# Prompt heads of a matrix memory: all chunks loaded at once, decay weights made up front, sums of two kinds in one bank, chunks pipelined by hand

## What was changed

All eight chunks of q, k and v are loaded into buffers of their own at the start. Decay exponents and weights of all chunks are made first, four PSUM banks in rotation, which later hold psN and psU. GpSimd makes `qs` (q times iw) and `wv` (v times wL and the scale of k). q, k and qs are transposed and copied together, so that the sum from the memory can be added to the sum over own tokens in one PSUM bank; `inter` and `tot` go. The loops are unrolled, C has two buffers, and the order of the calls on each engine is interleaved over chunks. Stores go from the SyncE queue.

```diff
@@ buffers
-        qk = sb("qk", [P, 2, 2, HB, DB])
-        va = sb("va", [P, 2, HB, V1])
-        qkT = sb("qkT", [P, 2, HB, P])
+        qk = sb("qk", [P, PT, 2, HB, DB])
+        va, wv = sb("va", [P, PT, HB, V1]), sb("wv", [P, PT, HB, V1])
+        qs, wl = sb("qs", [P, PT, HB, DB]), sb("wl", [P, PT, HB])
+        qkT = sb("qkT", [P, 2, 3, HB, P])
+        dw, sc = sb("dw", [P, PT, HB, P]), sb("sc", [P, 2, HB, P])
+        C = sb("C", [P, 2, HB, V1])
...
+        psT, psS = pb("psT", [P, 3, HB, P]), pb("psS", [P, HB, P])
+        psX = pb("psX", [P, AHEAD, 512])
+        psN, psU = psX[:, 0:2], psX[:, 2:4]
@@ SyncE
+                for c in range(PT):
+                    sp.dma_start(qk[:, c].rearrange("p a h d -> p (a h d)"), z[rows(c), OFF_QB:OFF_QB + 2 * BW]).then_inc(q_in[c], 16)
...
+                    sp.dma_start(va[:, c, :, 0:DB], z[rows(c), OFF_VB:OFF_VB + BW].rearrange("p (h d) -> p h d", h=HB)).then_inc(v_in[c], 16)
+                for c in range(PT):
+                    sp.wait_ge(h_ready, c + 1)
+                    sp.dma_start(h_out[rows(c), :], hb[:, c].rearrange("p h d -> p (h d)")).then_inc(stored, 16)
@@ GpSimd
+                pool.wait_ge(wl_ready, 1)
+                for c in range(PT):
+                    pool.wait_ge(q_in[c], 16)
+                    g.tensor_tensor(qs[:, c], qk[:, c, 0], cols[:, c, 2].unsqueeze(2).to_broadcast([P, HB, DB]), ALU.mult).then_inc(qs_ready, 1)
+                    pool.wait_ge(v_in[c], 16)
+                    g.tensor_tensor(wv[:, c], va[:, c], wl[:, c].unsqueeze(2).to_broadcast([P, HB, V1]), ALU.mult).then_inc(wv_ready, 1)
@@ TensorE
+                def spread(c):
+                    if c >= AHEAD:
+                        pe.wait_ge(args_ready, c - AHEAD + 1)
+                    for h in range(HB):
+                        last = M(psX[:, c % AHEAD, h * P:(h + 1) * P], rowsel[:, h], Mrow[:, rows(c)], start=True, stop=True)
+                    last.then_inc(m_spread, 1)
+                def turn(c):
+                    if c:
+                        pe.wait_ge(copied, c)
+                    pe.wait_ge(q_in[c], 16)
+                    for h in range(HB):
+                        T(psT[:, 0, h], qk[:, c, 0, h], ident)
+                        T(psT[:, 1, h], qk[:, c, 1, h], ident)
+                    pe.wait_ge(qs_ready, c + 1)
+                    for h in range(HB):
+                        last = T(psT[:, 2, h], qs[:, c, h], ident)
+                    last.then_inc(turned, 1)
+                def score(c):
+                    pe.wait_ge(copied, c + 1)
+                    if c:
+                        pe.wait_ge(sc_ready, c)
...
+                def update(c):
+                    pe.wait_ge(wv_ready, c + 1)
+                    if c:
+                        pe.wait_ge(C_ready, c)
...
+                def total(c):
+                    pe.wait_ge(sc_ready, c + 1)
+                    if c:
+                        pe.wait_ge(C_ready, c)
+                        pe.wait_ge(h_ready, c)
+                    pe.wait_ge(v_in[c], 16)
+                    for h in range(HB):
+                        last = M(two(psN, h), sc[:, c % 2, h], va[:, c, h], start=True, stop=c == 0)
+                        if c:
+                            last = M(two(psN, h), qkT[:, c % 2, 2, h], C[:, c % 2, h], start=False, stop=True)
+                    last.then_inc(summed, 1)
+
+                for c in range(PT):
+                    spread(c)
+                turn(0)
+                score(0)
+                turn(1)
+                pe.wait_ge(args_ready, PT)
+                for c in range(PT):
+                    update(c)
+                    if c + 1 < PT:
+                        score(c + 1)
+                    total(c)
+                    if c + 2 < PT:
+                        turn(c + 2)
@@ VectorE (decay, weigh, carry, finish: the steps of before, drain by drain)
+                for c in range(PT):
+                    decay(c)
+                weigh(0)
+                for c in range(PT):
+                    carry(c)
+                    if c + 1 < PT:
+                        weigh(c + 1)
+                    finish(c)
@@ ScalarE
+                for c in range(PT):
+                    act.wait_ge(args_ready, c + 1)
+                    a.activation(dw[:, c], dw[:, c], ACT.Exp, scale=-1.0).then_inc(dw_ready, 1)
+                for c in range(PT):
+                    copy_turned(c)
```

More of the change, by code:

```diff
@@ L1128, in mlstm_prompt @@
     V1 = DB + 1
+    SC = DB ** -0.5
+    AHEAD = 4
     with ExitStack() as ctx:
@@ L1132, in mlstm_prompt @@
         sem = Sems(nc, ctx, tag)
-        qk = sb("qk", [P, 2, 2, HB, DB])
-        va = sb("va", [P, 2, HB, V1])
-        qkT = sb("qkT", [P, 2, HB, P])
[L1136 to L1140, removed]
-        CT = sb("CT", [P, HB, DB])
-        ccol, iwcol, wlcol, emcol, dcol = (sb(n, [P, HB]) for n in ("ccol", "iwcol", "wlcol", "emcol", "dcol"))
@@ L1143, in mlstm_prompt @@
[L1143 to L1151, removed]
@@ L1152, in mlstm_prompt @@
-        args_ready, state_stored = sem("args_ready"), sem("state_stored")
+        qk = sb("qk", [P, PT, 2, HB, DB])
[4 more added lines that the diff above has]
+        C = sb("C", [P, 2, HB, V1])
+        r, hb = sb("r", [P, 2, HB]), sb("hb", [P, PT, HB, DB])
+        CT = sb("CT", [P, HB, DB])
@@ new lines, in mlstm_prompt @@
+        psT, psS = pb("psT", [P, 3, HB, P]), pb("psS", [P, HB, P])
+        psX = pb("psX", [P, AHEAD, 512])
+        psN, psU = psX[:, 0:2], psX[:, 2:4]
+        q_in, v_in = sem("q_in", PT), sem("v_in", PT)
+        ones_set, wl_ready, qs_ready, wv_ready = (sem(n) for n in ("ones_set", "wl_ready", "qs_ready", "wv_ready"))
+        m_spread, args_ready, dw_ready, turned, copied, scored, sc_ready = (
+            sem(n) for n in ("m_spread", "args_ready", "dw_ready", "turned", "copied", "scored", "sc_ready"))
@@ L1153, in mlstm_prompt @@
+        summed, updated, C_ready, h_ready, final, stored = (sem(n) for n in ("summed", "updated", "C_ready", "h_ready", "final", "stored"))
         two = lambda ps, h: ps[:, h // 2, (h % 2) * V1:(h % 2) * V1 + V1]
         all4 = lambda ps: ps[:, :, 0:2 * V1].rearrange("p a (b e) -> p a b e", b=2)
+        pairs = lambda ap: ap.rearrange("p (a b) e -> p a b e", b=2)
+        rows = lambda c: slice(c * P, (c + 1) * P)
         with nc.Block() as block:
@@ L1158, in _ @@
             def _(sp):
[L1159 to L1164, removed]
@@ L1165, in _ @@
-                sp.wait_ge(hb_free, PT + 2)
-                sp.wait_ge(final, 1)
-                sp.dma_start(C_out.rearrange("h e d -> e h d"), CT[:]).then_inc(state_stored, 16)
-                sp.dma_start(n_out.rearrange("h (d o) -> d h o", o=1), C[:, :, DB:V1], allow_slow_non_contiguous=True).then_inc(state_stored, 16)
-                sp.wait_ge(state_stored, 32)
+                for c in range(PT):
+                    sp.dma_start(qk[:, c].rearrange("p a h d -> p (a h d)"), z[rows(c), OFF_QB:OFF_QB + 2 * BW]).then_inc(q_in[c], 16)
+                    if c == 0:
+                        sp.wait_ge(ones_set, 1)
+                    sp.dma_start(va[:, c, :, 0:DB], z[rows(c), OFF_VB:OFF_VB + BW].rearrange("p (h d) -> p h d", h=HB)).then_inc(v_in[c], 16)
@@ new lines, in _ @@
+                for c in range(PT):
+                    sp.wait_ge(h_ready, c + 1)
+                    sp.dma_start(h_out[rows(c), :], hb[:, c].rearrange("p h d -> p (h d)")).then_inc(stored, 16)
+                sp.wait_ge(final, 1)
+                sp.dma_start(C_out.rearrange("h e d -> e h d"), CT[:]).then_inc(stored, 16)
+                sp.dma_start(n_out.rearrange("h (d o) -> d h o", o=1), C[:, PT % 2, :, DB:V1], allow_slow_non_contiguous=True).then_inc(stored, 16)
+                sp.wait_ge(stored, 16 * (PT + 2))
@@ new lines, in _ @@
+            @block.gpsimd
+            def _(pool):
+                g = nc.gpsimd
+                pool.wait_ge(wl_ready, 1)
[4 more added lines that the diff above has]
+                    g.tensor_tensor(wv[:, c], va[:, c], wl[:, c].unsqueeze(2).to_broadcast([P, HB, V1]), ALU.mult).then_inc(wv_ready, 1)
@@ L1171, in _ @@
             @block.tensor
             def _(pe):
[L1173 to L1197, removed]
@@ L1198, in _ @@
-                pe.wait_ge(chunk_done, PT + 2)
+                T, M = nc.tensor.transpose, nc.tensor.matmul
+                def spread(c):
[15 more added lines that the diff above has]
+                    last.then_inc(turned, 1)
@@ new lines, in score @@
+                def score(c):
[3 more added lines that the diff above has]
+                    for h in range(HB):
+                        last = M(psS[:, h], qkT[:, c % 2, 1, h], qkT[:, c % 2, 0, h], start=True, stop=True)
+                    last.then_inc(scored, 1)
+                def update(c):
+                    pe.wait_ge(wv_ready, c + 1)
+                    if c:
+                        pe.wait_ge(C_ready, c)
+                    for h in range(HB):
```

(84 more changed lines are left out.)

## The computation

```python
def step(carry, xs):                       # one chunk; b: batch, h: head, t/s: token
    C, n, m = carry
    qc, kc, vc, ic, fc = xs
    b = jnp.cumsum(fc, axis=-1)
    a = b + m[..., None]
    D = b[..., :, None] - b[..., None, :] + ic[..., None, :]
    D = jnp.where(tri, D, -jnp.inf)
    mt = jnp.maximum(a, jnp.max(D, axis=-1))
    Dw = jnp.exp(D - mt[..., None])        # decay weights
    iw = jnp.exp(a - mt)
    sc = jnp.einsum('bhtd,bhsd->bhts', qc, kc) * Dw
    num = iw[..., None] * jnp.einsum('bhed,bhtd->bhte', C, qc) + jnp.einsum('bhts,bhse->bhte', sc, vc)
    den = iw * jnp.einsum('bhd,bhtd->bht', n, qc) + jnp.sum(sc, axis=-1)
    h = num / jnp.maximum(jnp.abs(den), jnp.exp(-mt))[..., None]
    mL = mt[..., -1]
    wL = jnp.exp(b[..., -1:] - b + ic - mL[..., None])
    dec = jnp.exp(a[..., -1] - mL)
    C = dec[..., None, None] * C + jnp.einsum('bhs,bhse,bhsd->bhed', wL, vc, kc)
    n = dec[..., None] * n + jnp.einsum('bhs,bhsd->bhd', wL, kc)
    return (C, n, mL), h
```

## The kernel as it stood

| | before |
|---|---|
| median of 3 runs (lowest to highest) | 4406.25 us (4404.23 to 4424.24) |
| profiled execution: its own time / its span | 4409.78 us / 4408.2 us |
| TensorE matmul (PE) busy, whole span | 3628.5 us (82%) |
| VectorE (DVE) busy | 1635.3 us (37%) |
| ScalarE (ACT) busy | 918.0 us (21%) |
| GpSimd (POOL) busy | 1359.9 us (31%) |
| granted TensorE clock, mean | 0.881 |
| first instruction of the stage / first of the stage behind it | 897.88 us / 1034.98 us |

### Its profile

How to read it: one execution, slowest core, us unless ns; L and a number is a source line. 1 busy time by engine, 2 the same in 40 slices (tenths; PEclk the granted TensorE clock), 3 DMA queues, 4 the chain that set the end, 5 groups by cost and what they waited for, 6 DMA issues and landing times. The chain is left out here.

```text
span 4408.2 us, 59996 instructions
## 1 busy us (share of the span) xinstructions
PE 3628.5 (82%) x23826; PEld 3254.9 (74%) x23826; DVE 1635.3 (37%) x3163; ACT 918.0 (21%) x2181; POOL 1359.9 (31%) x1005
## 2 busy tenths in 40 slices
PE   3999883564189999999786689999975689999998
PEld 2999773454189999999785555665544589999997
DVE  4720053343533232322633344665643233232232
ACT  2001160021421010001112234554523121010012
POOL 2433111000153333334510023454420353433333
PEclk7999995566599999999897767999988899999999
DMA  3222237022314342331325301000022211111111
GB/s 126 89 92 90 86 104 268 21 62 58 123 51 150 93 144 83 121 104 60 119 84 185 70 15 29 16 15 15 1 99 97 75 38 40 49 43 50 44 45 58
DMA packets 311012, 342.62 MB, mean 78 GB/s; under 512 B 83808, under 2 KB 285376, under 8 KB 305236
## 3 DMA queue, kind: packets, MB, share of 16 engines
q1 hardware_dynamic: 285716, 200.48, 15.3%
q0 software_dynamic: 13648, 77.93, 5.0%
q10 hardware_dynamic: 11376, 60.45, 4.0%
HBM read 286.21 MB, written 106.92 MB: 89 GB/s over the span
## 5 line engine op out<-in xcount | busy, mean ns | idle before, releaser
L579 PE MATMUL ffn_ps<-ffn_x_hi,ffn_w_hi 128*128 128x384 f32 (+1 forms) x2112 | 687.4, 325 | 16.4 <-DVE ffn_x_lo L235 16.4
L579 PE MATMUL ffn_ps<-ffn_x_lo,ffn_w_hi 128*128 128x384 f32 (+1 forms) x2112 | 683.9, 324 | 0.0
L579 PE MATMUL ffn_ps<-ffn_x_hi,ffn_w_lo 128*128 128x384 f32 (+1 forms) x2112 | 682.7, 323 | 0.0
L424 POOL TENSOR_TENSOR ffn_w_hi<-ffn_w,ffn_zero 128x1024 fp32r<-128x1024 f32 (+2 forms) x152 | 253.8, 1670 | 910.8 <-PE ffn_ps L579 903.1
L2320 POOL TENSOR_TENSOR nsa_p_p<-nsa_p_p,nsa_p_w 128x63 f32<-128x63 f32 (+8 forms) x384 | 299.6, 808 | 513.4 <-DVE nsa_p_w L2276 502.1
L579 PEld LDWEIGHTS ffn_ps<-ffn_x_hi,ffn_w_hi 128*128 128x128 f32 x2112 | 398.2, 189 | 18.6 <-issue 18.6
L579 PEld LDWEIGHTS ffn_ps<-ffn_x_hi,ffn_w_lo 128*128 128x128 f32 x2112 | 398.4, 189 | 0.0
L579 PEld LDWEIGHTS ffn_ps<-ffn_x_lo,ffn_w_hi 128*128 128x128 f32 x2112 | 398.3, 189 | 0.0
L579 PE MATMUL ffn_ps<-ffn_h_hi,ffn_w_hi 128*128 128x384 f32 (+1 forms) x1056 | 344.7, 326 | 16.8 <-DVEq L649 16.8
L579 PE MATMUL ffn_ps<-ffn_h_lo,ffn_w_hi 128*128 128x384 f32 (+1 forms) x1056 | 343.4, 325 | 0.0
L579 PE MATMUL ffn_ps<-ffn_h_hi,ffn_w_lo 128*128 128x384 f32 (+1 forms) x1056 | 343.2, 325 | 0.0
(11 more groups left out here) (509 smaller groups left out, 6722.2 us busy)
## 6 DMA issues: line engine op xcount, KB each, us to landing
out<-in_cache_a_kv ACTq DMA_DIRECT2D x16, 2044.0 KB
ffn_w<-in_w_ffn_gate SPq DMA_DIRECT2D x44, 512.0 KB, 3.8
ffn_w<-in_w_ffn_up SPq DMA_DIRECT2D x44, 512.0 KB, 3.8
dil_s_kv<-in_cache_a_kv SPq DMA_DIRECT2D x16, 1024.0 KB, 37.2
dil_s_qb<-qk_ab POOLq DMA_DIRECT2D x24, 512.0 KB, 5.0
ffn_w<-in_w_ffn_down SPq DMA_DIRECT2D x32, 384.0 KB, 3.4
ffn_w<-in_w_ffn_down SPq DMA_DIRECT2D x32, 320.0 KB, 3.1
ab_in_w<-in_w_in_ab POOLq DMA_DIRECT2D x6, 1616.0 KB, 8.2
```

The lines of the kernel that those rows point to most:

```text
L424: g.tensor_tensor(hi, raw, zero.to_broadcast([P, kc * P]), ALU.subtract)
L579: last = nc.tensor.matmul(bank(q)[:, 0:n], x[:, slot, k], y[:, k, c:c + n], start=(k == 0 and m == 0), stop=(k == kc - 1 and m == 2))
```

## On the chip

The kernel now needs 1.3% less time.

| | before | after |
|---|---|---|
| median (lowest to highest, 4 runs each) | 4405.51 us (4404.23 to 4424.24) | 4352.59 us (4347.97 to 4361.09) |
| ratio of the runs, 95% interval | | 0.987 (0.9846 to 0.9893) |
| profiled execution / its span | 4409.78 / 4408.2 us | 4351.66 / 4350.0 us |
| stage: first q load to the first load of the stage behind it | 898.07 to 1034.98: 136.9 us | 894.38 to 971.29: 76.9 us |

The kernel is faster by 1.3%: 52.9 us between the medians, about 57 us by the ratio. Between the two profiles the stage itself is 60.0 us shorter; of the 58.2 us between the spans the stages ahead of it give 3.7 us and those behind it take back 5.5 us. Neither was changed, and with one profile of each these few us aren't explained.

A forecast was written before the change was run, and what follows sets the result against it. TensorE was taken to bound the stage: head about 21 us and loop about 53 us put the closing transposes near 973 us, not 1019.77 us. After an allowance, 42 us off gave 4364 us, 8 times in 10 between 4352 and 4388 us.

The forecast's parts named there:

- What bounds the stage before: Stage before: no engine full, 116.5 us for eight chunks; TensorE idles 32.1 us before transposes, granted clock 0.66 mid-stage.
- TensorE bounds the loop after: Loop after the change: other chunks' work fills TensorE during closing; ScalarE copy about 1.5 us leaves some 0.6 us stall.
- The head: Stage start before the loop: eight decay groups, partly at 2.09 us, transposes, copy, scores, transposes; about 21 us from 898 us.
- A chunk of the loop: TensorE at the high clock: four groups of 1.16 us, twelve transposes about 1.7 us, stall 0.6 us; 6.9 us.
- The sum: Predicted stage time: head about 21 us plus loop about 53 us, closing transposes near 973 us in place of 1019.77 us.
- Some 5 us taken off: Allowance in the stage for waits between engines and part of the time at the low clock, leaving 42 us gain.
- The way to end slower: Loop: low clock, 11.3 us a chunk, some 4 us waits; kernel about 4430 us; slower by over 0.5%: 0.03.

## Review

### Why the prediction was right in kind and too small in size

The main cause of the measured gain is that TensorE no longer waits for VectorE to close a chunk before it begins the next. With the changed kernel's chunks put back into strict order, everything else kept, the stage went from 76.9 us back to 131.3 us (136.9 us before the change). Of these 54.4 us, 22.2 us come from the clock: filled with matmuls nobody reads, the strict order took 109.1 us at a granted clock of 0.98, without them 131.3 us at 0.66. The other 32.2 us are the waits themselves. What is left, 5.6 us of 60.0 us, is all that the loads and decay weights up front, the single bank for both sums and the copies saved bring without the overlap, with the four more transposes a chunk and the longer head set against them; what they bring with it, and whether the chunks could overlap without them, was not measured. These are stage lengths from one profile of each kernel; the medians of the strict order with and without the filling differ by 21.1 us, close to the 22.2 us.

- *What bounds the stage before: no engine, but the order, and the low clock.* Right. Filling the waits of the kernel before, with nothing else changed, raised the clock of its loop from 0.67 (904 to 1020 us) to 0.94 and took the stage from 136.9 to 111.6 us.
- *TensorE bounds the loop after, with one hole of 0.6 us a chunk for a copy of 1.5 us.* Right: TensorE was busy for 36.76 of the loop's 42.46 us, and the hole and the copy measured 0.65 us and 1.45 us.
- *The head takes about 21 us.* Right: 20.6 us from the stage's start to the first update.
- *A chunk of the loop is four groups of 1.16 us, 1.7 us of transposes and the hole: 6.9 us, the loop 53 us.* This is the step that failed: 5.79 us and 42.46 us. The sum added up the recorded lengths of groups, but a group begins before the one ahead of it is recorded as ended. The trace of before showed that already. The 1.16 us are those of eight passes of the sum over own tokens, which began at 1015.25 us behind a wait, and the matmuls for C behind them began 0.99 us later:

```profile
1016.24 1.06 PE L1196 MATMUL mlstm_p_psI<-mlstm_p_wv,mlstm_p_qk 128*128 128x129 f32 x8
```

- *The same step, by its parts.* In the changed kernel's loop a pass is recorded with 0.275 us, but the next one starts 0.11 us after it; so a group of eight is seven steps of 0.11 us and one whole pass (1.06 us, or 1.16 us behind a wait), and most of its last pass lies under the next group when one follows. The sixteen passes of the two sums take 1.78 us where the sum had 2.32 us, and the twelve transposes, from 947.58 to 948.89, 1.31 us where it had 1.7 us (a figure that doesn't follow from the group of four it names: three times 0.66 us is 1.98 us). With the other two groups that is 1.1 us a chunk. The rest of the loop's 10.5 us is that three chunks are short and not the last one alone: 4.90 us for the first, which has no sum from the memory, and 4.49 and 4.10 us for the last two, which have no transposes to do for a later chunk. The Trainium skill's page "TensorE: Matmul & The Clock Gate", section "Back-to-back issue gap", says that the gap between back-to-back matmuls is what matters for sustained throughput. The trace agrees: what counted in the loop was the 0.11 us from start to start, not the 0.275 us of a pass.
- *Some 5 us taken off for waits between the engines and time at the low clock.* This failed too: the loop's clock was 1.00 throughout, and beside the hole for the copy one wait of 1.2 us was left. The sum took the high clock for the loop without a reason; the filled kernels show one, that the clock stays up when the waits are gone. From the stage's first load to its closing transposes the changed kernel takes 63.1 us, where the sum had 75 us and the kernel before took 121.7 us; so these transposes moved forward by 58.6 us in the stage, not by the 46.8 us of the sum or the 42 us that were left of it. The median of 4352.59 us lies at the range's lower end of 4352 us, and the ratio of 0.987 on the 4406.25 us of before gives 4349 us, below it.
- *The way to end slower: the clock stays low and the sums wait each time for the output of the chunk before.* It didn't happen in the changed kernel. With its chunks put into strict order something near that case is seen: 13.68 us a chunk, a granted clock of 0.66, and a kernel at 0.9978 of the one before (0.9953 to 1.0002).

The clock fell with the waits: it was 0.66 in the strict order and 0.98 in the same order with its waits filled. The Trainium skill's page "TensorE: Matmul & The Clock Gate", section "HAM oscillation — how this bites in real kernels", tells of a kernel in which waits for DMA between short bursts of matmuls throttle the clock again at every burst. The trace agrees in kind, with waits of another sort: 3.10 us for VectorE and 1.54 us for ScalarE in each chunk of the strict order.

### What to carry to other kernels

When a loop over chunks has a serial tail on another engine, count the tail twice: once as TensorE's wait, and once as the clock that falls in that wait and slows the work behind it; here these were 32.2 us, the wait for the copy among them, and 22.2 us. Whether the clock has a part can be measured alone, by filling the waits with matmuls that nobody reads, before anything is reordered. And take the length of a dense stream from the distance between the starts of its instructions, not by adding the recorded lengths of groups, each of which counts its last instruction in full (0.275 us here, with the next one starting 0.11 us after it).

### What the runs showed of the hardware that was not expected

- The decay rows kept TensorE busy for 13.97 of 14.00 us with matmuls of 4 rows, and the granted clock stayed at 0.50 for all of it, in both kernels with the strict order too (0.50 over 15.20 us in the one shown). It rose behind the first chunk's transposes: 0.79 over the 6.62 us of turn, score and turn, and the first scores, at 912.71 us, already took 1.16 us for eight passes. In the strict order without filling it rose later, during the first chunk's update (0.50 to 912.70 us, 0.65 from there to 916.00). No run here isolates the reason.
- With sixteen loads issued one behind the other, the core's DMA moved 327 GB/s over 14 us. Issuing them took SyncE up to 1.89 us for a load of q and k, against 0.36 us for the first, but TensorE waited for none of them: it was busy with the decay rows until 908 us. GpSimd did wait: for the first load, then 0.86 us for the second load of q and k and 0.24 us for a later one.
